# Splitting every second weight chunk of the gate projections in two halves

### Which function is being tuned?

```python
h = rmsnorm(x, norm_mix[l])
(u_ssm, q_lat, kv_lat, k_rope, hg_q, hg_f, hg_i, hg_g, gate_logits) = jnp.split(h @ w_in[l], split_at, axis=-1)
y_ssm = s5_mixer(...)
y_mla = mla_mixer(...)
y_hg = hgrn2_mixer(hg_q, hg_f, hg_i, hg_g, ...)     # a gated scan over time, 4 heads of 128
gates = jax.nn.sigmoid(gate_logits).reshape(bsz, s, N_BRANCH, D_MODEL)   # 3 x 1024 columns
merged = gates[:, :, 0] * y_ssm + gates[:, :, 1] * y_mla + gates[:, :, 2] * y_hg
x = x + merged @ w_out[l]
```

### Which lines change?

Gates 1 to 5 of both mixers split their second and fourth chunk; the first and third, and gate 0, stay whole. ScalarE makes a rounded copy of the activation (GTH, in the storage of OT) and VectorE its low part (in HTL), for which TensorE waits ahead of gate 1. The weights' low parts are VectorE's: gate 1's two after its scans, one more in each step of the tree.

```diff
@@ -72,6 +72,7 @@
 
 
         ht_at, _ = nc.bump_sbuf(KT * S * 4)
+        ot_at, _ = nc.bump_sbuf(8 * S * 4)
         m_at, _ = nc.bump_sbuf(5760 * 4)
         X = sb("X", [P, TT, DM])
         XN = sb("XN", [P, TT, DM])
@@ -91,7 +92,10 @@
         HV = sb("HV", [P, TT, 512])
         HG = sb("HG", [P, TT, 512])
         UT = sb("UT", [P, 4, S])
-        OT = sb("OT", [P, 8, S])
+
+
+        OT = nc.alloc_sbuf_tensor_at("OT", [P, 8, S], F32, offset=ot_at)
+        GTH = nc.alloc_sbuf_tensor_at("GTH", [P, KT, S], F32R, offset=ot_at)
         PB = sb("PB", [P, 2048])
         W = sb("W", [P, RSLOTS, WCOLS])
         WH = sb("WH", [P, HSLOTS, WCOLS], F32R)
@@ -373,15 +377,20 @@
                 for _ in token_steps(*args, **how):
                     pass
 
-            def token_steps(tag, wname, l, act, K, c0, cols, low="dve", kstep=2):
+            def token_steps(tag, wname, l, act, K, c0, cols, low="dve", kstep=2, halves=None):
 
                 ps = [begin(*tag, tt) for tt in range(TT)]
                 for k0 in range(0, K, kstep):
-                    n, w = chunk(tag, rows(wname, l, k0, kstep, c0, cols), kstep, cols, low)
+                    src = act
+                    if halves and k0 // kstep % 2:
+                        n, w = chunk(tag, rows(wname, l, k0, kstep, c0, cols), kstep, cols)
+                        src = halves
+                    else:
+                        n, w = chunk(tag, rows(wname, l, k0, kstep, c0, cols), kstep, cols, low)
                     need_rows(act, k0 + kstep)
                     for tt in range(TT):
                         for k in range(kstep):
-                            m = product(ps[tt][:, 0:cols], act, w,
+                            m = product(ps[tt][:, 0:cols], src, w,
                                         lambda a: a[:, k0 + k, tt * P:tt * P + P], lambda b: b[:, k, :],
                                         k0 + k == 0, k0 + k == K - 1)
                         if k0 + kstep == K:
@@ -675,11 +684,14 @@
                     token_out(("ukv", l, h), "mla_w_ukv", l, kvlT, 2, h * 512, 512, low=None)
                 if l == 0:
                     ssm_out(l, 3)
-                for n in range(2):
-                    token_out(("gate", l, n), "w_in", l, HTF, KT, 3360 + 512 * n, 512, low=None)
+                gate_halves = (GTH, HTL)
+                token_out(("gate", l, 0), "w_in", l, HTF, KT, 3360, 512, low=None)
+                pe.wait_ge(sem["gate_in"], l + 1)
+                token_out(("gate", l, 1), "w_in", l, HTF, KT, 3360 + 512, 512, low=None, halves=gate_halves)
                 level(l, 0)
                 for n in range(2, 6):
-                    token_out(("gate", l, n), "w_in", l, HTF, KT, 3360 + 512 * n, 512, low=None)
+                    token_out(("gate", l, n), "w_in", l, HTF, KT, 3360 + 512 * n, 512, low=None,
+                              halves=gate_halves)
                     level(l, 2 * n - 3)
                     if n < 5:
                         level(l, 2 * n - 2)
@@ -1474,6 +1486,11 @@
                         vt = vtok[:, tt, half * 256:half * 256 + 256].rearrange("p (h c) -> p h c", c=VD)
                         link(copy(kt[:, :, 0:NOPE], ps[:, :, 0:NOPE], HRSTD[:, 0, 2 + tt:3 + tt]))
                         free_after(copy(vt, ps[:, :, NOPE:P], HRSTD[:, 0, 2 + tt:3 + tt]), *name)
+                full("y", l, 3)
+                for k in range(2):
+                    part = lambda t: t[:, 4 * k:4 * k + 4, :].rearrange("p a b -> p (a b)")
+                    ins = copy(part(GTH), part(HTF))
+                signal(ins, "gate_high", l + 1)
                 if l == 0:
                     setup_rest()
                 def level_exps(i):
@@ -1502,8 +1519,11 @@
                 gate(1)
                 for n in range(2, 6):
 
+                    needed = split_before["gate", l, n, 1]
                     level_exps(2 * n - 3)
+                    split_to(needed - 1)
                     level_exps(2 * n - 2)
+                    split_to(needed)
                     if n == 4:
                         for q in range(4):
 
@@ -2029,6 +2049,12 @@
                 if l == 0:
                     ssm_y(l, 3)
                 link(dve.memset(hA, 0.0))
+                dve.wait_ge(sem["gate_high"], l + 1)
+                for k in range(2):
+                    part = lambda t: t[:, 4 * k:4 * k + 4, :].rearrange("p a b -> p (a b)")
+                    ins = tt_(part(HTL), part(HTF), part(GTH).bitcast(F32), ALU.subtract)
+                signal(ins, "gate_in", l + 1)
+                first = split_before["gate", l, 0, 0]
                 dve.wait_ge(sem["log_f"], l + 1)
 
                 for h in range(HGH):
@@ -2036,6 +2062,7 @@
                         v = hB[:, h, b * P:b * P + P]
                         link(dve.tensor_tensor_scan(hD[:, h, b * P:b * P + P], ONES[:, 0:1].broadcast_to([P, P]), v,
                                                     0.0, ALU.mult, ALU.add))
+                split_to(first + 2)
                 link(dve.tensor_copy(hB, hD))
 
                 def level_diff(i):
@@ -2095,6 +2122,7 @@
                     lambdas()
                 for i in range(1, 9):
                     level_diff(i)
+                    split_to(first + 2 + i)
                     if i >= 2:
                         level_take(i - 2)
                     level_mul(i)
```

### What does the profiler show before the change?

How to read it: one execution, slowest core, us unless ns; L and a number is a source line. 1 busy time by engine, 2 the same in 40 slices (tenths; PEclk the granted TensorE clock), 3 DMA queues, 4 the chain that set the end, 5 groups by cost and what they waited for, 6 DMA issues and landing times.

```text
span 2005.3 us, 26362 instructions
## 1 busy us (share of the span) xinstructions
PE 1845.9 (92%) x9853; PEld 1433.0 (71%) x9853; DVE 1148.1 (57%) x1814; ACT 874.1 (44%) x1416; POOL 149.1 (7%) x193
## 2 busy tenths in 40 slices
PE   7999999879999989999887999798899999879998
PEld 5674556569998746555666998646699874659987
DVE  7982535446556694445454555555566655556665
ACT  3323434355344412334445445425555542455554
POOL 4000003020000000001202000100300000030000
PEclk9999999989999999999999999899899999999999
DMA  5435433335556334444143655342256544226654
GB/s 145 131 112 146 125 128 116 126 100 159 172 173 190 104 88 142 138 126 150 64 157 98 194 179 181 113 136 74 82 172 189 169 147 126 84 63 180 179 171 144
DMA packets 186195, 274.56 MB, mean 137 GB/s; under 512 B 25608, under 2 KB 121332, under 8 KB 186068
## 3 DMA queue, kind: packets, MB, share of 16 engines
q1 hardware_dynamic: 185204, 269.86, 44.0%
q0 software_dynamic: 864, 3.02, 0.6%
HBM read 271.78 MB, written 1.05 MB: 136 GB/s over the span
## 4 chain that ended last, share of the span: by engine, by line
PE 85%; DVE 6%; ACT 4%; issue 3%; POOL 1%; DMA 0%; DVEq 0%; ACTq 0%; POOLq 0%
PE bank L368 44%; PE bank L366 31%; PE bank L481 2%; PE bank L579 1%; PE bank L502 1%; ACT XN L1270 1%; PE bank L510 1%; PE bank L871 1%; PE bank L743 1%; ACT XN L1230 1%; ACT WH L1230 0%; POOL WL L1008 0%; DVE HTL L1761 0%; PE bank L550 0%; DVE X L1983 0%
## 5 line engine op out<-in xcount | busy, mean ns | idle before, releaser
L1230 ACT ACTIVATE WH<-W 128x1024 fp32r<-128x1024 f32 x328 | 347.4, 1059 | 410.0 <-PE bank L368 337.9
L1008 DVE TENSOR_TENSOR WL<-W,WH 128x1024 fp32r<-128x1024 f32 x288 | 352.9, 1225 | 288.8 <-ACT WH L1230 286.9
L368 PE MATMUL bank<-HTH,WH 128*128 128x256 f32 x1536 | 438.7, 286 | 2.5 <-DVE CT L1940 2.5
L368 PE MATMUL bank<-HTL,WH 128*128 128x256 f32 x1536 | 436.9, 284 | 0.0
L368 PE MATMUL bank<-HTH,WL 128*128 128x256 f32 x1536 | 436.7, 284 | 0.0
L368 PEld LDWEIGHTS bank<-HTH,WH 128*128 128x128 f32 x1536 | 297.4, 194 | 4.8 <-DVE CT L1940 2.7
L368 PEld LDWEIGHTS bank<-HTL,WH 128*128 128x128 f32 x1536 | 297.3, 194 | 0.5 <-issue 0.5
L368 PEld LDWEIGHTS bank<-HTH,WL 128*128 128x128 f32 x1536 | 297.1, 193 | 0.0
L368 PE MATMUL bank<-WH,HTH 128*128 128x512 f32 x544 | 218.5, 402 | 20.3 <-DVE HTL L1750 11.5
L366 PE MATMUL bank<-W,HTF 128*128 128x512 f32 (+1 forms) x576 | 230.4, 557 | 0.0
L368 PE MATMUL bank<-WL,HTH 128*128 128x512 f32 x544 | 215.3, 396 | 0.0
(11 more groups left out here) (367 smaller groups left out, 2026.1 us busy)
## 6 DMA issues: line engine op xcount, KB each, us to landing
W<-in_w_in SPq DMA_DIRECT2D x132, 512.0 KB, 3.6
W<-in_ffn_w_gate_up SPq DMA_DIRECT2D x176, 256.0 KB, 3.1
W<-in_w_up SPq DMA_DIRECT2D x176, 256.0 KB, 3.3
W<-in_ffn_w_down SPq DMA_DIRECT2D x44, 512.0 KB, 3.3
W<-in_w_down SPq DMA_DIRECT2D x44, 512.0 KB, 3.3
W<-in_w_out SPq DMA_DIRECT2D x32, 512.0 KB, 3.5
W<-in_ssm_w_glu SPq DMA_DIRECT2D x16, 512.0 KB, 3.6
W<-in_x_w_kv SPq DMA_DIRECT2D x16, 512.0 KB, 3.4
```

The lines of the kernel that those rows point to most:

```text
L368: m = pe.matmul(out, at_a(a[x]), at_b(b[y]), start=(start and i == 0), stop=(stop and i == 2), skip_group_check=True)
L1008: eng.tensor_tensor(WL[:, m % HSLOTS, 0:width], W[:, n % RSLOTS, 0:width], h, ALU.subtract)\
L1230: copy = lambda dst, src, scale=1.0: act.activation(dst, src, ACT.Copy, scale=scale)
```

### What were the times without the change?

| | |
|---|---|
| time, median of 3 runs | 2007.1 us (2006.16 to 2011.75) |
| the profiled execution: time, span | 2007.12 us, 2005.3 us |
| TensorE busy, share of the span | 1845.9 us, 92% |
| VectorE busy | 1148.1 us, 57% |
| ScalarE busy | 874.1 us, 44% |
| GpSimd busy | 149.1 us, 7% |
| DMA, mean | 137 GB/s |
| chain that ended last: TensorE, VectorE, ScalarE | 85%, 6%, 4% |
| stretch 184 to 275 us (gates 2 to 5 of the first layer): TensorE, VectorE, ScalarE busy | 89.81, 42.94, 34.98 us of 91.00 |

### What did the forecast say?

The prediction took TensorE to bound the stretch, running six gate projections back to back. 22 us of idling less 12.5 us saved made 9.5 us more, 2016.5 us; it predicted 2016 us, between 2006 and 2026 us.

### What happened to the run time?

Run time went up by 0.96%.

The changed kernel takes 2028.33 us (median of 4 runs, 2027.21 to 2029.61) against 2007.22 us before: the ratio is 1.0096, with an interval of 1.0078 to 1.0114, so it is slower by 15.7 to 22.9 us. The profiled execution has a span of 2025.4 us, 20.1 us more than before.

A forecast was written before the change was run, and what follows sets the result against it.

The forecast's parts named there:

- The stall: Gate 1's second chunk: TensorE reaches it at 173.3 us, low part ready at 184.4 us; idle some 11 us a layer.
- Its two causes: Gate 1: ScalarE's second copy waits for a load before evicting gate 0; VectorE makes the first low part after eight scans.
- The saving: Gates 1 to 5, both layers: 80 products swapped for halves remove 12.5 us, 1.25 us a gate.
- Gates 2 to 5 should then keep their saving: Gates 2 to 5: no waits, since the forced look-ahead gives their low parts early; 1.25 us saved a gate.
- The way to the other side: Gate 0's eviction not held up by the load: low part at about 178.4 us, wait 5 us a layer, 2004.6 us.

### Why the time rose, and where the prediction was right and wrong

**The main cause.** VectorE's program has the low part of gate 1's second chunk behind eight scans, the scans wait for ScalarE's Ln, and that waits for gate 0's eviction. So TensorE, which needs that low part, stood still for 11.20 us in the first layer and 11.35 us in the second. With the two low parts moved ahead of the scans and nothing else changed, the kernel took 2001.0 us instead of 2028.3 us, and less than the 2007.1 us of the kernel without the change.

**The stall: right.** The prediction had 11 us a layer, from a low part ready at 184.4 us; the trace has the two low parts from 183.75 us on and TensorE's start at 185.03 us. Its two causes hold as well. With the eviction put ahead of the copy that waits for a load, 4.87 us of the wait were left, and the kernel took 2015.8 us.

**The saving: right in kind, too small.** It was put at 1.25 us a gate, from the pace of another projection; a gate that doesn't wait went from 13.73 to 12.33 us, 1.40 us, or 14.0 us for ten instead of 12.5.

**"Gates 2 to 5 should then keep their saving": wrong.** This is the step that failed: the prediction put the waits of these gates at nothing, as the forced look-ahead would give their low parts early. The copies were early, the low parts were not. Gate 2's fourth chunk waited 1.36 and 1.31 us for its low part, which VectorE makes after the tree's second difference. The second of two levels of the tree waited 0.44 us behind gate 4 in the first layer and 0.36 us behind gate 3 in the second, again for VectorE. That is 3.5 us of waits, or 4.6 us of time with the edges of these four waits (the sum below). They stay when gate 1's stall is taken away: with the low parts ahead of the scans gate 2's fourth chunk still waited 1.34 and 1.23 us. By the order of the rows gate 2's wait is of the same kind as the stall: ScalarE copies up to two chunks ahead before it evicts a finished gate, and where the second isn't loaded yet the scan tree is held up, and with it the low part behind the tree's step. No run took these waits away, so that is read from the timeline and not shown by a change. With gate 1 kept whole, gate 2's wait grew to 2.5 us a layer, and the kernel took 2009.1 us, no faster than before.

**What follows a stall: left out.** Behind the two long waits the clock granted to TensorE was 0.66 and 0.57 of full speed, and the twelve products of gate 1's second chunk took 4.19 and 4.78 us, where those of gate 2's fourth took 2.90 us. The cost is 1.3 + 1.9 = 3.2 us, and the sum had no term for it.

**The sum.** In the stretch of the gates, 22.55 us of stall, 3.5 us of small waits and 3.2 us of slow clock less 14.0 us of saving make 15.2 us; the stretch grew by 17.0 us. The other 1.8 us lie at the edges of the six waits. In gate 3, where nothing waits, the whole products are recorded from 214.76 to 218.36 us and the next product starts at 217.79 us; a wait is counted from the later of these two times. So gate 2's last two chunks took 7.85 us (from 203.34 to 211.19 us) and gate 3's 6.16 us (from 220.93 to 227.09 us), 1.69 us more for a wait of 1.36 us. At some 0.3 us for each wait, an estimate from such pairs, six waits give the 1.8 us.

The forecast had 9.5 us more. In the stretch it missed 3.5 us of small waits, 3.2 us of slow clock, 1.8 us at the edges and 0.5 us of the stall, and the larger saving gave 1.5 us back; this alone would make 2024 us. Beyond the stretch the medians have another 4.1 us, and the profiles 3.1 us, in code that the change doesn't touch, and their cause stays open. The measured change is known to within 15.7 to 22.9 us, which holds the 17.0 us. With only the storage of one buffer moved, the profiled execution was 4.5 us longer than that of before though its stretch was not, while the median over ten stayed at 2008.4 us beside 2010.5 us for the kernel before. So no run shows a cost of the moved buffers. The kernel before, unchanged, had a median of 2007.12 us in 21 runs on one chip and of 2010.51 us in 13 runs on another, a difference about as large; what makes executions of the same code differ so stays open.

**The way to the other side** was said to be an eviction not held up by the load, at 2004.6 us. With just that its wait was 4.87 us a layer, as said, but the kernel took 2015.8 us: the small waits and the slow clock are in it too, and the stretch was 3.65 us longer than before (98.55 and 98.59 us), where the forecast had the kernel 2.5 us faster.

### What carries over to other kernels?

When an operation is handed to an engine that has room on average, read from the timeline what stands ahead of it in that engine's program: here VectorE was idle from 161.1 to 180.1 us, its operand was ready at 168.5 us, and it could not start because it was written behind work that waited for another engine. A look-ahead that waits for a load must not stand ahead of an eviction on which other engines depend. Count a wait of TensorE at its length and what the clock can lose behind it: here 1.3 and 1.9 us behind 11.20 and 11.35 us.

### What did the runs show of the hardware?

The granted clock fell during the two long waits and came back only some way into the work behind them: it was 1.00 in the stretch before the change, 0.67 and 0.73 over the waits, and 0.66 and 0.57 over the twelve products behind them. The timeline after, second layer: the wait, then products of the same shape first at 0.43 us from start to start and at the end 0.23 us.

```profile
832.30 0.79 PE L372 MATMUL bank<-WH,GTH 128*128 128x512 f32 x1 [11.35 <-DVE WL L1020]
832.90 0.63 PE L372 MATMUL bank<-WL,GTH 128*128 128x512 f32 x1
833.32 0.63 PE L372 MATMUL bank<-WH,HTL 128*128 128x512 f32 x1
833.75 0.63 PE L372 MATMUL bank<-WH,GTH 128*128 128x512 f32 x1
...
836.61 0.40 PE L372 MATMUL bank<-WL,GTH 128*128 128x512 f32 x1
836.84 0.40 PE L372 MATMUL bank<-WH,HTL 128*128 128x512 f32 x1
837.08 3.59 PE L370 MATMUL bank<-W,HTF 128*128 128x512 f32 x8
```

These are the levels of 1.2 and 2.4 GHz. The Trainium skill, "TensorE: Matmul & The Clock Gate", section "Wait — 56ns, not 53.3ns?", gives 426.7 ns from start to start for 512 columns at the lower clock and 215.7 ns at the full one; the trace agrees at the lower (832.90 to 833.32 us, to 833.75 us), and has 230 ns at the full one (836.61 to 836.84 us), which is what counts here. How much a wait costs in this way isn't settled by its length: with gate 1 kept whole, the 2.54 us in the first layer were followed by a chunk of 4.40 us, and the 2.52 us in the second by one of 2.87 us.

TensorE did nothing else in the first layer's wait: it was busy for 0.03 us of the 11.20 us from 173.80 us on. By the same page of the Trainium skill, section "Step-by-step: what each phase is for", matmuls stay in program order; the trace agrees, as gate 1's third chunk, which is whole and needs no low part, ran only behind the second, at 189.22 us, though no load was moving from 177.3 to 184.7 us that it could have waited for.
